# The down pieces of an expert kernel move between the up pieces, the links of h one split later, and the fetched rows are added one unit later

**Trace summary.** The page is one execution under the profiler, slowest core; times in us unless marked ns, Lnnn a source line. Parts: engine busy times, 40 slices in busy tenths (PEclk is TensorE's granted clock), DMA queues, the critical chain, the costliest instruction groups (busy, mean ns, idle before and its releaser), DMA issues.

```text
span 1313.3 us, 16394 instructions
## 1 busy us (share of the span) xinstructions
PE 1251.5 (95%) x6471; PEld 1085.0 (83%) x6471; DVE 1105.3 (84%) x871; ACT 930.7 (71%) x720; POOL 44.2 (3%) x57
## 2 busy tenths in 40 slices
PE   9999999999999999999999999999999999999794
PEld 8988888889888888888787887978788788887573
DVE  6987555578889999898988989898898988998795
ACT  5575444454777788787877878778787877888672
POOL 1000000010000000000000010000000000001100
PEclk9999999999999999999999999999999999999897
DMA  9948555545559999999999999999999999999991
GB/s 325 344 134 285 188 188 190 190 151 185 196 189 364 392 412 367 397 393 399 401 371 412 370 411 410 387 398 384 414 366 408 400 378 409 391 405 404 369 403 55
DMA packets 143558, 434.52 MB, mean 331 GB/s; under 512 B 8964, under 2 KB 50996, under 8 KB 131188
## 3 DMA queue, kind: packets, MB, share of 16 engines
q1 hardware_dynamic: 139936, 421.07, 84.9%
q0 software_dynamic: 3456, 12.32, 2.8%
q10 hardware_dynamic: 84, 0.02, 0.0%
HBM read 428.40 MB, written 4.98 MB: 330 GB/s over the span
## 4 chain that ended last, share of the span: by engine, by line
PE 63%; DVE 23%; issue 7%; DMA 3%; ACT 3%; POOL 0%; ACTq 0%; DVEq 0%; POOLq 0%
DVE w_lo L1003 20%; PE turn L1659 7%; PE turn L1661 7%; PE turn L1660 7%; PE accp L1659 6%; PE accp L1660 6%; PE accp L1661 6%; PE turn L1771 4%; PE turn L1768 4%; PE turn L2002 4%; ACT w_hi L644 3%; DMA raw<-in_we_down 2%; PE turn L1770 2%; PE turn L1769 2%; DVE h_e L1375 1%
## 5 line engine op out<-in xcount | busy, mean ns | idle before, releaser
L1003 DVE TENSOR_TENSOR w_lo<-raw,w_hi 128x1792 fp32r<-128x1792 f32 (+3 forms) x449 | 899.0, 2039 | 105.0 <-ACT w_hi L644 102.1
L644 ACT CAST w_hi<-raw 128x1792 fp32r<-128x1792 f32 (+2 forms) x443 | 757.8, 1725 | 166.2 <-PE accp L1661 41.3
L2079 PE MATMUL turn<-w_hi,t_both 128*128 128x448 f32 x512 | 196.0, 383 | 22.0 <-DVE w_lo L1003 21.0
L2080 PE MATMUL turn<-w_lo,t_both 128*128 128x448 f32 x512 | 188.0, 367 | 0.0
L1659 PE MATMUL turn<-w_hi,a_hi 128*128 128x448 f32 x496 | 184.1, 371 | 1.5 <-DVE w_lo L1003 1.5
L1661 PE MATMUL turn<-w_hi,a_lo 128*128 128x448 f32 x496 | 181.9, 367 | 0.0
L1660 PE MATMUL turn<-w_lo,a_hi 128*128 128x448 f32 x496 | 181.9, 367 | 0.0
L2079 PEld LDWEIGHTS turn<-w_hi,t_both 128*128 128x128 f32 x512 | 96.6, 189 | 52.3 <-issue 30.3
L2080 PEld LDWEIGHTS turn<-w_lo,t_both 128*128 128x128 f32 x512 | 96.9, 189 | 6.9
L1659 PEld LDWEIGHTS turn<-w_hi,a_hi 128*128 128x128 f32 x496 | 93.2, 188 | 10.9 <-DVE w_lo L1003 2.1
L1661 PEld LDWEIGHTS turn<-w_hi,a_lo 128*128 128x128 f32 x496 | 93.1, 188 | 8.5
(11 more groups left out here) (291 smaller groups left out, 1559.0 us busy)
## 6 DMA issues: line engine op xcount, KB each, us to landing
raw<-in_we_gate SPq DMA_DIRECT2D x128, 896.0 KB, 7.3
raw<-in_we_up SPq DMA_DIRECT2D x128, 896.0 KB, 8.2
raw<-in_we_down SPq DMA_DIRECT2D x96, 1024.0 KB, 7.6
raw<-in_w_in SPq DMA_DIRECT2D x18, 1024.0 KB, 9.3
raw<-in_we_down SPq DMA_DIRECT2D x32, 512.0 KB, 7.4
raw<-in_w_down SPq DMA_DIRECT2D x11, 1024.0 KB, 5.0
raw<-in_w_gate SPq DMA_DIRECT2D x10, 1024.0 KB, 5.4
raw<-in_w_up SPq DMA_DIRECT2D x10, 1024.0 KB, 5.5
```

The lines of the kernel that those rows point to most:

```text
L644: nc.scalar.copy(w_hi[:, p % PARTS, 0:filled(p)], raw[:, p % RING, 0:filled(p)]).then_inc(hi_done, 1)
L1003: return nc.vector.tensor_tensor(out, whole, hi.bitcast(f32), ALU.subtract)
L2079: nc.tensor.matmul(to[:, c, :], few, wh[:, kk, c, :], start=(k == 0), stop=False)
L2080: last = nc.tensor.matmul(to[:, c, :], few, wl[:, kk, c, :], start=False, stop=(k == KD - 1))
```

**Timings so far.**

| | us |
|---|---|
| median of three runs | 1315.69 |
| lowest and highest run | 1313.88, 1317.72 |
| the profiled execution, its own time | 1315.08 |
| its span, first to last instruction | 1313.3 |
| PE busy | 1251.5 |
| DVE busy | 1105.3 |
| ACT busy | 930.7 |

**Reference program.**

```python
logits = (x @ w_router).astype(jnp.float32)
top_vals, top_idx = lax.top_k(logits, TOP_K)
gates = jax.nn.softmax(top_vals, axis=-1)
...
for e in range(N_EXPERTS):
    out = out + combine[..., e:e + 1] * ((jax.nn.silu(x @ wg[e]) * (x @ wu[e])) @ wd[e])
```

**Modification.** Four things are edited.

1. The order of the pieces. A unit now takes its four gate pieces and then `u d u d d u u d`, where d are the down pieces of the unit before. Unit 0 has no down pieces; unit 31 keeps `u u u u d d d d`, and its own four down pieces come last as they did. A table `PLACE` gives each piece its position, and SP, ACT, DVE and PE all follow it. Each engine still works through the pieces by position.
2. The links of h of a light unit stand one split later on ACT and DVE: the first split after the gate pieces comes ahead of `silu_few` and `times_few`, the second ahead of `round_few` and `rest_of_few`. `times_up` and `leave_up` still stand three pieces after the last up piece, which now are the last down piece and the first two gate pieces of the next unit.
3. `add_rows` 0 and 1 move from `after_up` of unit 29 to that of unit 30, `add_rows` 2 and 3 from `after_up` of unit 30 to the middle of unit 31, behind the split of its third piece after gate.
4. `know_tokens` and `rest_of_tokens` stand behind the unit's own last split instead of behind `times_up`, and PE waits for `tokens_known` before the next unit's gate. `keep_ys` waits for the fourth down piece by name.

```diff
-    def step_at(i):
-        return MOE_AT + (U_PIECES * i - 4 if i else 0)
+    def mixed(i):
+        return "uuuu" if i == 0 else "uuuudddd" if i == N_UNITS - 1 else "ududduud"
+    PLACE = {}
+    for unit in range(N_UNITS):
+        for which in ["gate"] * 4 + [{"u": "up", "d": "down"}[c] for c in mixed(unit)]:
+            of = unit - (which == "down")
+            PLACE[which, of, sum((which, of, j) in PLACE for j in range(4))] = MOE_AT + len(PLACE)
+    for pair in range(4):
+        PLACE["down", N_UNITS - 1, pair] = MOE_AT + len(PLACE)
...
 # ACT (DVE's list has the same splits, with times_few, rest_of_few, times_up)
             for i in range(N_UNITS):
-                b = step_at(i)
-                if i and light(i - 1):
-                    silu_few(i - 1)
-                elif i:
-                    round_h(i - 1)
-                splits(b + 4, b + 5)
-                if i and light(i - 1):
-                    round_few(i - 1)
+                b = gate_piece(i, 3) + 1
+                ahead = up_piece(i, 3) + 3
+                if i and light(i - 1):
+                    split_hi(b)
+                    silu_few(i - 1)
+                    split_hi(b + 1)
+                    round_few(i - 1)
+                else:
+                    if i:
+                        round_h(i - 1)
+                    splits(b, b + 1)
+                split_hi(b + 2)
                 if kept_at(i) is not None:
                     keep_ys(kept_at(i))
-                split_hi(b + 6)
                 leave_gate(i)
...
+                splits(b + 3, min(unit_end, ahead))
+                leave_turned(i)
+                splits(unit_end + 1, ahead)
                 if light(i):
                     leave_up(i)
+                if i < N_UNITS - 1:
+                    splits(ahead + 1, gate_piece(i + 1, 3))
...
 # DVE, after_up and the loop
-                if i in (N_UNITS - 3, N_UNITS - 2):
-                    for k in range(TOP_K):
-                        add_rows(TOP_K * (i - (N_UNITS - 3)) + k)
+                if i == N_UNITS - 2:
+                    add_rows(0)
+                    add_rows(1)
...
+                if i == N_UNITS - 1:
+                    add_rows(2)
+                    add_rows(3)
...
 # PE
-                for pair in range(4):
-                    if pair == 2 and i:
-                        amid_up(i)
-                    rows_pair(i, 1, pair)
-                if i:
-                    down(i - 1)
+                pairs = {"u": 0, "d": 0}
+                for c in mixed(i):
+                    if c == "u":
+                        if pairs[c] == 2 and i:
+                            amid_up(i)
+                        rows_pair(i, 1, pairs[c])
+                    else:
+                        if pairs[c] == 2 and i == N_UNITS - 1:
+                            turn_h(i)
+                        down(i - 1, pairs[c])
+                    pairs[c] += 1
```

More of the change, by code:

```diff
@@ L129, in filled @@
     def filled(p):
-        q = p - MOE_AT
-        if q < 0:
-            return PIECE
-        at = q + U_PIECES - MOE_PIECES if q >= MOE_PIECES - 4 else (q - 8) % U_PIECES if q >= 8 else q
-        return 2 * WIDE if at < 8 else len(blocks_of(at - 8)) * D
+        if p < MOE_AT:
+            return PIECE
+        which, _, pair = IN_ORDER[p - MOE_AT]
+        return len(blocks_of(pair)) * D if which == "down" else 2 * WIDE
     ctx = ExitStack()
@@ L507, in expert_part @@
                 return w[0, ds(ranked_expert[rank(kind, k)], 1), r0:r0 + n * P].rearrange("o (p j) d -> p (o j) d", j=n)
[L509 to L516, removed]
-                        for pair in range(4):
-                            load(step_at(i) + 4 * j + pair,
-                                 expert_rows(w, ORDER[i], k)[:, 2 * pair:2 * pair + 2, s * WIDE:(s + 1) * WIDE])
-                if i:
[L521 to L524, removed]
+            for which, i, pair in IN_ORDER:
+                k, s = expert_step(i)
+                if (which, i, pair) == ("gate", ORDER.index("L"), 0):
+                    sp.wait_ge(tokens_known, 1)
+                    ranked_expert = [sp.value_load(expert_of[0:1, q:q + 1], min_val=1, max_val=E - 1)
+                                     for q in range(OTHERS)]
+                if which == "down":
+                    r0 = (BLOCKS * s + 2 * pair) * P
+                    load(down_piece(i, pair), expert_part(we_down, ORDER[i], k, r0, len(blocks_of(pair))))
+                else:
+                    w = we_gate if which == "gate" else we_up
+                    load(PLACE[which, i, pair],
+                         expert_rows(w, ORDER[i], k)[:, 2 * pair:2 * pair + 2, s * WIDE:(s + 1) * WIDE])
             for i, (n, cols) in enumerate(OUT_PARTS):
@@ L824, in leave_gate @@
             def leave_gate(i):
-                used(step_at(i) + 3)
+                used(gate_piece(i, 3))
                 if light(i):
@@ L857, in keep_ys @@
                 kind, k = KEPT[j]
-                used(step_down(units(kind, k)[-1]) + 1)
+                used(down_piece(units(kind, k)[-1], 3))
                 if j:
@@ L1528, in _ @@
                 after_up(i)
[L1529 to L1536, removed]
+                if i < N_UNITS - 1:
+                    splits(ahead + 1, gate_piece(i + 1, 3))
+            splits(up_piece(N_UNITS - 1, 3) + 4, MOE_AT + MOE_PIECES - 1)
             rest_of_last_h()
@@ L2072, in rows_pair @@
                 to = (gate_banks, up_banks)[which]
-                wh, wl = wide_rows(split(step_at(i) + 4 * which + pair))
+                wh, wl = wide_rows(split((up_piece if which else gate_piece)(i, pair)))
                 for kk in range(2):
@@ L2084, in rows_pair, with down @@
                 last.then_inc(piece_used, 1)
-            def down(i):
+            def down(i, pair):
                 _, s = expert_step(i)
[L2089 to L2094, removed]
+                if pair == 0:
+                    pe.wait_ge(e_hT_lo, i + 1)
+                add = few_down_pair if light(i) else down_pair
+                add(pair, split(down_piece(i, pair)), s == 0, s == QUARTERS - 1).then_inc(piece_used, 1)
             def last_down():
-                first = step_down(N_UNITS - 1)
+                first = down_piece(N_UNITS - 1, 0)
                 for c, cols in enumerate(LAST):
@@ L2164, in before_gate @@
                     pe.wait_ge(xg_done, visit_at(i - 1) + 1)
+                if i - 1 in SUM_AT:
+                    pe.wait_ge(tokens_known, SUM_AT.index(i - 1) + 1)
                 if i - 1 == PICK_AT:
```

57 lines of the change are left out of this document (33 added, 24 removed).

**Estimate beforehand.** PE was taken to bound the heavy half, DVE's late chain of splits and links the light half. Gains of 18 (order) and 5 (`add_rows`) less 1 (lists) made 22: 1315.1 to 1293 us, range 1272 to 1312.

**Outcome.** Change in run time: -1.1%.

The changed kernel takes 1301.01 us (median of 4 runs, 1299.16 to 1302.68), the kernel before 1315.11 (4 runs). The ratio is 0.9892, with a 95% interval of 0.9879 to 0.9906. So 14.1 us are gained; 22 were forecast, and 1293. Where its extra 1.7 lies is told with the terms of the prediction, further down.

The account below looks back on a forecast made before the run.

Parts of the forecast that it names:

- What bounds the kernel: Pairs: PE bounds the heavy half (29.5 us); in the light half DVE's late splits and links cause 3.1 us of waits.
- The light half: New piece order leaves waits of 1.1 ahead of up 0 and 0.55 ahead of down 0; gain 1.2 us, taken as 1.5.
- Twelve pairs: Twelve pairs of a heavy and a light unit: 18 us gained, ends +38 and -13.
- The lists behind `times_up`: `choose` and `usable_choices`: PE waits 0.8 in unit 1; with smaller lists of units 4 to 6 a loss of 1 us.
- `add_rows`, 5: `add_rows` one unit later removes PE's 7.93 us wait near the end; 5 us gained in units 29 and 30, at most 10.5.
- The later links: Heavy half: first split after gate starts about 3 us sooner, but PE was not waiting for it; worth nothing there.
- the 18: Gain in us booked for the new piece order over twelve pairs, at 1.5 a pair.
- Rival 4: The stop only moves: second gather does not fit its 11.3 us, DVE stands in unit 31 up to 8; 1301; chance 0.09.
- Rival 3: Light halves: the turn waits for `times_up`, deciding from about 1.5 us a pair; slower, 1324 us; chance 0.09.
- Rival 2: All PE waits and stream gaps go: pairs run at 53.6 us, the end keeps its 10.5; 1267 us; chance 0.12.
- Rival 1: The stream of transfers ends last already, so only the stop near the end goes; 1310 us; chance 0.20.
- What was to be seen: Pairs every 55 us, rate above 400 GB/s, two light-half waits, ACT's silu wait about 1, no DVE idle ahead of L1493.

Follow-up runs that it names:

- kernel with the lists moved: Kernel after with `choose` and `usable_choices` moved from behind `times_up` to behind `know_tokens`, ahead of the next gate's splits: 1299.87 us, 0.9893.
- heavy units' other order: Kernel after with u d u d u u d d in heavy units, light units as changed: 1299.02 us, 0.9884.

**Why the prediction was partly right, step by step.**

**What bounds the kernel: right.** The heavy half was PE's 29.5 and is 29.33, without a wait. The light half was a late DVE chain; doubling one link of it in the kernel after showed that it still ends last there.

**The light half: right to a twentieth of a microsecond, then rounded up.** The worked-out gain was 1.2 a pair and the eleven pairs show 1.23. I took 1.5, for a reserve of the interleaved order against side work. It isn't there: before, the average pair was 0.9 above the one without side work (56.9 against 56.0), after it is 1.0 above (55.66 against 54.69). That part of the term was argued and not read from a row; it cost 0.27 x 11 = 3.0.

**"Twelve pairs": one too many.** The first light half, in unit 3, had hardly a wait to lose (0.20), since after the three heavy units DVE was ahead. The new order gave it the waits of all others, and it takes 1.8 longer (turn to turn 26.08 before, 27.88 after) where my sum booked 1.5 of gain: 3.3 off. I followed one pair in the middle and multiplied; the pairs at the edges had to be looked at by themselves.

**The lists behind `times_up`: the right place and size.** I took a loss of 1, with PE's wait of 0.8 for one gate piece; it is 0.88 there and 1.3 from turn to turn.

**`add_rows`, 5: near in size, but not for the reason given.** By the profile of after units 29 and 30 got 5.07 shorter (63.91 to 58.84), unit 31's loads took 2.0 more (26.93 to 28.91), and what follows the last load 1.1 more: 2.0 is left. But this is the slowest execution of its kernel. The kernel with the lists moved has the same code in these units, and its windows, cut at the same landings, are shorter:

```profile
1181.82:1239.18 57.36, 50.36 (x249) 40.59 (x248) 50.22 (x29) 45.81 (x33) 5.32 (x3) 1.00 1.02 411
1239.18:1268.65 29.47, 25.23 (x131) 20.33 (x130) 28.76 (x18) 22.15 (x16) 3.49 (x2) 1.00 0.94 382
1268.65:1297.01 28.36, 11.30 (x55) 9.26 (x54) 15.52 (x30) 7.55 (x14) 1.48 (x2) 0.74 0.11 39
```

Here 6.6 are gained in units 29 and 30, 2.5 given back in unit 31, and 1.1 gained behind the last load. From the turn of unit 26 to the end it takes 198.8 us, the runs with the links back and with the heavy units' other order 198.4 and 198.9, where before took 202.8: so 3.9 to 4.4 are gained behind the pairs, and the 2.0 of after is low by some 2 us that only this execution lost. Why it lost them is open.

The reason was wrong in two places. My 60.0 for units 29 and 30 held the bytes of four gathers, and after the move two of them lie in unit 31, which I did not look at. With `add_rows` back where it was, all four lie in units 29 and 30 again, and these take what I had summed:

```profile
1181.71:1242.33 60.62, 52.12 (x254) 42.70 (x253) 53.06 (x32) 45.89 (x34) 7.87 (x5) 0.97 1.02 411
```

And I put the whole gain down to the move. That same run, without the move, takes 199.8 us behind the turn of unit 26, 2.9 less than before (one execution of each): the new order alone already gives most of this gain, for the gathers have time to land in it. In the runs the move is worth some 2 us in the old order and nothing that can be measured in the new.

**The later links, nothing: right.**

The terms: 13.6 for eleven pairs where 18 stood for twelve, -3.2 for the start, the first light half with it, where -1 stood, and for the end, where 5 stood, 2.0 by the profile of after and about 4 by the three others. With 4 they make 14.4, and the medians gained 14.1. So the step that failed most is the 18: the 1.5 a pair (3.0 over) and its use for the first light half (3.3 over) are 6.3 of the 7.9 us by which the forecast was too large.

**The rivals.** Rival 4 has the measured time, 1301, by chance: its mechanism, DVE waiting for the second gather, did not happen; the wait next to the additions in unit 31, 2.47, is for DVE's own work. Rival 3 fell: the transposes of h wait for `times_up` in three of the twelve light halves, 0.41 us at most (1.5 was its point), and more room took these waits away but left the pairs as long as they were. Rival 2 fell, for the two waits remain. Rival 1 is half true now. The stream was not the bound before, or the order alone could have given nothing; but in the light half it moves 412 GB/s, the best rate in the earlier trace rows and one more, so little more may be to be had there; no run tests it. The 358 GB/s that the Trainium skill gives as a core's limit for loads from HBM ("DMA: Bandwidth & Descriptors", section "Where 436 GB/s comes from") is passed by every window of the pairs.

**What was to be seen.** The rate rose above 400 (402), the pairs take 55.66 where 55 was named, the two waits of the light half stand where they were named (two halves show a third, of 0.88 and 0.54), and no idle time stands ahead of L1506. ACT's wait ahead of silu fell to nothing, not to 1.

**What to carry to other kernels.**

Where several engines follow one hand-written order, work out one period by the durations of the trace, instruction by instruction: it can come out to a tenth of a microsecond. Then multiply only over the periods that look like it, and give those at the edges, where an engine comes in ahead, a sum of their own. When a transfer or a link is moved, add up the stretch that it moves into too, and book nothing that no row shows. Before a term is judged by one profile, lay beside it the profiles of other runs that have the same code in that stretch.

**What the hardware showed that I had not expected.**

A PE wait of about 1 us in each light half left the granted clock at 1.00 throughout (after, 488 to 1100 us). With the wait at about 2.06, the same pattern had 4 of 11 halves followed by some 3.4 us at 1.2 GHz (5 us at 0.66 of full are 3.4 us at half), behind the waits that ended at 528.7, 700.4, 870.9 and 1040.9 us, every third of them. The wait of 2.47 to 2.51 us in unit 31 stands in eight of the kernels: in three (after, `add_rows` alone, and the heavy units' other order) some 3.4 us at 1.2 GHz follow it, in the other five none. So a wait of the same length is sometimes free of this and sometimes not.

Pieces of 896 KB and 1 MB, issued from one queue with six slots, were moved at 411 to 412 GB/s in whole units, and gathers beside them did not lower that total: units 29 and 30 ran at 411 GB/s with two gathers and with four. They take their bytes out of it: with four these units took 60.62 us, with two 57.36, and the 1.05 MB between them are 2.6 us at 411 GB/s.
